# The final norm of a two-layer decoder step: squares inside the last product, and eight stores for one

## The chip, the cores and the metric

The kernel runs on one core of a Trainium2 chip. A core has a matrix engine (TensorE, PE in the profile; its weight loads are PEld), a vector engine (VectorE, DVE), an engine for functions of one tensor (ScalarE, ACT), a general engine (GpSimd, POOL) and an engine that here only issues transfers (SyncE, SP). Each runs its own list of instructions in order; they meet at semaphores. On-chip memory has 128 partitions (SBUF), TensorE adds up in PSUM, and 16 DMA engines move data between SBUF and DRAM. The metric is the device time of one execution in microseconds (us).

## The reference

One inference step of two layers over 512 prompt tokens and 8 x 8 sample tokens, with a model width of 1024. Only its end matters here:

```python
def rmsnorm(x, g):
    x32 = x.astype(jnp.float32)
    y = x32 * lax.rsqrt(jnp.mean(x32 * x32, axis=-1, keepdims=True) + EPS)
    return (y * g).astype(x.dtype)

def swiglu(xn, w_gate, w_up, w_down):
    return (jax.nn.silu(xn @ w_gate) * (xn @ w_up)) @ w_down
...
    x = x + swiglu(rmsnorm(x, g_ffn), w_gate, w_up, w_down)   # the last step of each layer
...
    y_prompt = rmsnorm(hp, g_final)
    y_sample = rmsnorm(hs, g_final)
```

So the last product of the kernel is the second half of `@ w_down` of layer 2, and behind it stands the final norm over the 1024 features of each token.

## The kernel before

The activations stay in SBUF as `XT`, 128 partitions x 8 blocks (`KB`) x 576 tokens (`NT`): feature 128k + p of a token lies in block k, partition p. A sum over features is therefore a sum over blocks (adds of whole blocks on DVE) and then over partitions, which TensorE does with a matrix of ones (`stats_of_x`, line 604).

**Products.** Weights come in units of 512 KB through `RAW`; ACT copies a unit into `WH`, rounded (`upper`), GpSimd makes the remainder `WL` (`rests`, line 1040), and TensorE multiplies hi x hi, hi x lo and lo x hi (`three`), so every 128 x 128 x 288 product is three matmuls on line 602. The list of each engine is written out by hand, and SP loads the units in order, three ahead.

**The last product** (stage `dn1`, layer 2) has 12 units. Three units make a pair of blocks of the output; after units 3, 6, 9 and 12 (counted from 1) DVE adds the two blocks to `XT` (line 2068), each add posting `gemm_evac`. ACT copies the units 2 to 11 in a loop, `upper(dn, i)`; the copy of unit i waits until TensorE is through with unit i - 2. In the first layer the same loop also prepares the next layer's first norm: at i = 5, 8 and 11 ACT squares the two blocks that are done (`square`, line 1093, into the two buffers of `SQ`) and makes a scaled copy of each; DVE adds the squares up in `RS` (`add_square`, line 1398; its first step is a copy, line 1402, the others are adds, line 1405) and makes a remainder of each block (`x_rest`, line 1395).

**The final norm** comes behind the last product, with signals of its own (`fin_sq`, `fin_used`, `fin_stat`, `fin_var`, `fin_sqrt`, `fin_ready`). ACT waits for all adds into `XT`, then squares eight blocks; DVE sums them into `RS`; TensorE sums over partitions with four matmuls on `ONES` and `RS`; DVE makes mean plus epsilon (line 2082), ACT the root, DVE the reciprocal (line 2084) and the eight scalings of `XT` by `g_final` and `RS` (line 2087). The last scaling releases SP, which stores all of `XT` in one transfer to `o["y"]` (line 593), waits until it has landed (`y_stored`) and ends. `o["y"]` is laid out as `XT`: 128 rows of 8 x 576 numbers.

Of the kernel before, what the change touches and what calls it, by code (L numbers as in the profile page):

```python
# [27 lines left out]
D = 1024  # L28
# [4 lines left out]
DEPTH = 2  # L33
KB = D // 128
# [8 lines left out]
EPS = 1e-6  # L43
# [17 lines left out]
U0, B0, UNITS, BLOCKS = {}, {}, 0, 0  # L61
SHARED = 2
for _name, _units, _blocks in STAGES:
    U0[_name], B0[_name] = UNITS, BLOCKS
    UNITS, BLOCKS = UNITS + _units, BLOCKS + _blocks
# [3 lines left out]
ACT = mybir.ActivationFunctionType  # L69
# [5 lines left out]
COL = {"kd": 0, "kds": 6, "half": 12, "batch": 14, "cd": 22, "cds": 25, "final": 28, "bd4": 36}  # L75
# [24 lines left out]
    "oh_ready": 8, "ol_ready": 8, "as_done": 4, "nmx_ready": 4, "p_exp": 4, "pn_ready": 4, "pt_done": 4,  # L100
    "pt_ready": 4, "pv_done": 8, "ah_ready": 8, "al_ready": 8, "xs_out": 4, "qz_ready": 2, "xt_done": 4,
    "xmx_ready": 4, "xexp_ready": 4, "xp_done": 4, "xpt_ready": 4, "xh2_ready": 4,
    "xl2_ready": 4, "gu_s": 22, "gu_h": 22, "hh_ready": 22, "hl_ready": 22, "fin_sq": 8, "fin_used": 8,
    "fin_stat": 1, "fin_var": 1, "fin_sqrt": 1, "fin_ready": 2, "qz_zero": 1,  "swap_done0": 192, "swap_done1": 192,
    "dve_step": 217, "act_step": 5, "pool_step": 18,
}
PER.update({f"piece_loaded{i}": 16 * (KV_AT.count(i) + MEM_AT.count(i)) for i in range(KV_SLOTS)})
# [24 lines left out]
def build(nc, t, o):  # L132

    ctx = ExitStack()
    with ctx:
        def sig(name, base=0):
            return Signal(nc, ctx, name, base)
# [17 lines left out]
        XT = place("XT", [128, KB, NT], r_x)  # L155
# [39 lines left out]
        RS, RSM = sb("RS", [128, NT]), sb("RSM", [128, NMEM])  # L195
# [46 lines left out]
        def halves(pair):  # L242

            return PS[:, 1024 * pair:1024 * pair + 1024].rearrange("p (h x) -> p h x", h=2)[:, :, 0:HALF]

        def two(ap):

            return ap.rearrange("p (h x) -> p h x", h=2)
# [163 lines left out]
        gu_h = sig("gu_h")  # L412
        hh_ready = sig("hh_ready")
        hl_ready = sig("hl_ready")
        fin_sq = sig("fin_sq")
        fin_used = sig("fin_used")
        fin_stat = sig("fin_stat")
        fin_var = sig("fin_var")
        fin_sqrt = sig("fin_sqrt")
        fin_ready = sig("fin_ready")  # L420
        swap_done = [sig(f"swap_done{i}") for i in range(2)]

# [10 lines left out]
        def _(sp):  # L433
# [5 lines left out]
            for l in range(DEPTH):  # L439
# [145 lines left out]
                for f in range(2):  # L585
# [3 lines left out]
                        sp.dma_start(VECS[:, 0:NVEC], t["vecs"][l + 1]).then_inc(vecs_loaded.sem, 16)  # L589
                    units(f"gu{f}", "w_gu", 4, 2 * FG, f)  # L590
                    units(f"dn{f}", "w_dn", 0, 12, f)
            sp.wait_ge(fin_ready.sem, 2)
            sp.dma_start(o["y"], XT[:, :, :]).then_inc(y_stored.sem, 16)

            sp.wait_ge(y_stored.sem, 16)
            for s in (*kout_stored, vout_stored, st_stored, sc_stored, conv_stored, m_stored):
                sp.wait_ge(s.sem, s.at(DEPTH, 0))

# [1 line left out]
        def _(pe):  # L600
# [3 lines left out]
            def stats_of_x(layer, n, used, done):  # L604

                pe.wait_ge(used.sem, used.at(layer, KB * (n + 1)))
                for h in range(2):
                    last = mm(bank(6 + h, 0, HALF), ONES[:, :], RS[:, h * HALF:h * HALF + HALF], True, True)
                last.then_inc(done.sem, 1)
# [416 lines left out]
                                                 WH[:, s, w], WL[:, s, w], hi, lo, k == 0, k == FG - 1)  # L1026
                            last.then_inc(unit_done.sem, 1)
            pe.wait_ge(gemm_evac.sem, gemm_evac.at(DEPTH, 0))
            stats_of_x(0, 0, fin_used, fin_stat)

        @block.gpsimd
        def _(pool):
# [41 lines left out]
        def _(act):  # L1074
            def do(out, in_, func, **kw):
                return nc.scalar.activation(out, in_, func, **kw)  # L1076
# [6 lines left out]
            for l in range(DEPTH):  # L1083
# [13 lines left out]
                def x_upper(name, k):  # L1097
                    do(XH[:, k, :], XT[:, k, :], ACT.Copy, scale=gain(name, k)).then_inc(xh_ready.sem, 1)
# [241 lines left out]
                for f in range(2):  # L1340
                    gu, dn = f"gu{f}", f"dn{f}"
                    for b in range(FG):
                        n = FG * f + b
                        upper(gu, 2 * b + 2)
                        act.wait_ge(gemm_evac.sem, gemm_evac.at(l, B0[gu] + 2 * b + 1))
                        do(FT[:, b % 2, :], FT[:, b % 2, :], ACT.Silu).then_inc(gu_s.sem, 1)
                        upper(gu, 2 * b + 3)
                        if f == 1 and b == 0:
                            act.wait_ge(unit_done.sem, unit_done.at(l, U0["dn0"] + 12))
                        act.wait_ge(gu_h.sem, gu_h.at(l, n + 1))  # L1350
                        do(HH[:, b, :], FT[:, 2 + b % 2, :], ACT.Copy).then_inc(hh_ready.sem, 1)
                    for i in range(SPLIT_SLOTS, 14 if f == 0 else 12):
                        upper(dn, i)
                        if f == 1 and l + 1 < DEPTH and i in (5, 8, 11):
                            act.wait_ge(vecs_loaded.sem, vecs_loaded.at(l + 1, 16))
                            for k in (2 * (i // 3) - 2, 2 * (i // 3) - 1):
                                act.wait_ge(gemm_evac.sem, gemm_evac.at(l, B0[dn] + k + 1))
                                square(0, k, l + 1)
                                x_upper("mix", k)
                    if f == 1 and l + 1 < DEPTH:  # L1360
                        upper(dn, 12)
                        for k in (KB - 2, KB - 1):
                            act.wait_ge(gemm_evac.sem, gemm_evac.at(l, B0[dn] + k + 1))
                            x_upper("mix", k)
                            square(0, k, l + 1)
                        upper(dn, 13)

            act.wait_ge(gemm_evac.sem, gemm_evac.at(DEPTH, 0))
            for k in range(KB):
                if k >= 2:  # L1370
                    act.wait_ge(fin_used.sem, fin_used.at(0, k - 1))
                do(SQ[:, k % 2, :], XT[:, k, :], ACT.Square).then_inc(fin_sq.sem, 1)
            act.wait_ge(fin_var.sem, fin_var.at(0, 1))
            do(RS[:, :], RS[:, :], ACT.Sqrt).then_inc(fin_sqrt.sem, 1)

        @block.vector
        def _(dve):
# [10 lines left out]
            for l in range(DEPTH):  # L1388
# [657 lines left out]
                for f in range(2):  # L2046
                    gu = f"gu{f}"
                    for b in range(FG):
                        n = FG * f + b
                        if n >= 2:  # L2050
                            dve.wait_ge(gu_h.sem, gu_h.at(l, n - 1))
                        block_done(gu, 2 * b)
                        tt(two(FT[:, b % 2, :]), halves(0), two(RS[:, :]), ALU.mult).then_inc(gemm_evac.sem, 1)  # L2053
                        block_done(gu, 2 * b + 1)
                        if n >= 2:
                            dve.wait_ge(hh_ready.sem, hh_ready.at(l, n - 1))
                            dve.wait_ge(hl_ready.sem, hl_ready.at(l, n - 1))
                        tt(two(FT[:, 2 + b % 2, :]), halves(1), two(RS[:, :]), ALU.mult).then_inc(gemm_evac.sem, 1)  # L2058
                        dve.wait_ge(gemm_evac.sem, gemm_evac.at(l, B0[gu] + 2 * b + 2))
                        dve.wait_ge(gu_s.sem, gu_s.at(l, n + 1))  # L2060
                        tt(FT[:, 2 + b % 2, :], FT[:, 2 + b % 2, :], FT[:, b % 2, :], ALU.mult).then_inc(gu_h.sem, 1)
                        if f == 1 and b == 0:
                            dve.wait_ge(unit_done.sem, unit_done.at(l, U0["dn0"] + 12))
                        dve.wait_ge(hh_ready.sem, hh_ready.at(l, n + 1))
                        tt(HL[:, b, :], FT[:, 2 + b % 2, :], HH[:, b, :].bitcast(f32), ALU.subtract).then_inc(hl_ready.sem, 1)  # L2065
                    for b in range(8):
                        dve.wait_ge(unit_done.sem, unit_done.at(l, U0[f"dn{f}"] + 3 * (b // 2) + 3))
                        tt(two(XT[:, b, :]), halves(b % 4), two(XT[:, b, :]), ALU.add).then_inc(gemm_evac.sem, 1)  # L2068
                        if f == 1 and l + 1 < DEPTH and b % 2 == 1:
                            for k in (b - 1, b):  # L2070
                                if b < KB - 1:
                                    add_square(l + 1, sq_ready, sq_used, 0, k)
                                x_rest(0, "mix", k, l + 1)
                                if b == KB - 1:
                                    add_square(l + 1, sq_ready, sq_used, 0, k)
                dve.wait_ge(gemm_evac.sem, gemm_evac.at(l, BLOCKS))

            for k in range(KB):
                add_square(0, fin_sq, fin_used, 0, k)
            dve.wait_ge(fin_stat.sem, fin_stat.at(0, 1))  # L2080
            sums = PS[:, 3072:4096].rearrange("p (h x) -> p h x", h=2)[:, :, 0:HALF]
            ts(two(RS[:, :]), sums, 1.0 / D, EPS, ALU.mult, ALU.add).then_inc(fin_var.sem, 1)
            dve.wait_ge(fin_sqrt.sem, fin_sqrt.at(0, 1))
            V_.reciprocal(RS[:, :], RS[:, :]).then_inc(fin_ready.sem, 1)
            dve.wait_ge(fin_ready.sem, fin_ready.at(0, 1))
            for k in range(KB):
                last = stt(XT[:, k, :], XT[:, k, :], COLS[:, COL["final"] + k:COL["final"] + k + 1], RS[:, :],
                           ALU.mult, ALU.mult)
            last.then_inc(fin_ready.sem, 1)

# [150 lines left out]
```

## Time and profile before

| what | value |
|---|---|
| time, median of 3 runs | 2143.83 us (2143.52 to 2144.51) |
| span of the profiled execution, first to last instruction | 2143.1 us |
| TensorE busy | 1998.0 us, 93% of the span |
| DVE / ACT / GpSimd busy | 891.7 / 596.3 / 672.8 us |
| mean granted TensorE clock | 0.969 |
| moved by DMA | 226.55 MB, mean 106 GB/s |

The span is measured inside one profiled execution; the time of a run also holds what lies around it, which is 0.7 us by these numbers; the profiled execution has no time of its own on record beside its span. All positions below are microseconds from the start of the span. A granted clock of 1.00 means 2.4 GHz, 0.50 means 1.2 GHz. Line 1076 is the helper through which ACT's instructions go, line 602 that of TensorE's matmuls.

### The profile page before, as it was taken

Reading aid. Unit: us, or ns where it says so; the run is one execution under the profiler, and the core shown is the slowest. Engines: PE = TensorE matmul, PEld = TensorE weight load, DVE = VectorE, ACT = ScalarE, POOL = GpSimd, SP = SyncE. Lnnn points to the kernel's source line nnn. Section 1 sums busy time; section 2 is a strip of 40 time slices with the busy share of each in tenths; the row PEclk is TensorE's granted clock in tenths of the full one; section 3 lists DMA queues with packets and bytes.
Section 4 is the critical chain, followed back from the end, with each engine's and each line's share of the span. In section 5 each row is a group of like instructions: output and inputs, shape, how many; then the busy total and the mean of one; then the engine's idle time right before and its main releaser. Section 6 shows DMA issues by size and latency. Waiting matters only on the chain.

```text
span 2143.1 us, 31940 instructions
## 1 busy us (share of the span) xinstructions
PE 1998.0 (93%) x13986; PEld 1859.5 (87%) x13986; DVE 891.7 (42%) x1268; ACT 596.3 (28%) x835; POOL 672.8 (31%) x322
## 2 busy tenths in 40 slices
PE   7999998699899999999999989968989999999994
PEld 7997775599699999999999968748977999999994
DVE  5527776432434320332344567753332433113313
ACT  4114521132333221222311164212333322222211
POOL 2333012333033344333333310143311333334341
PEclk9999899799999999999999989978999999999997
DMA  5422223534322222222343222245261222222221
GB/s 188 134 88 70 92 67 140 191 131 179 117 69 80 89 79 89 89 79 82 110 157 122 80 80 85 88 150 219 79 238 48 79 79 80 89 89 80 89 80 53
DMA packets 64114, 226.55 MB, mean 106 GB/s; under 512 B 10932, under 2 KB 13656, under 8 KB 61672
## 3 DMA queue, kind: packets, MB, share of 16 engines
q1 hardware_dynamic: 63976, 224.52, 30.0%
q8 instruction: 110, 1.80, 0.3%
q14 instruction: 28, 0.23, 0.0%
HBM read 207.19 MB, written 13.76 MB: 103 GB/s over the span
## 4 chain that ended last, share of the span: by engine, by line
PE 88%; DVE 7%; ACT 2%; issue 1%; POOL 1%; DMA 0%; DVEq 0%; ACTq 0%; SPq 0%
PE PS L602 87%; DVE CY L1563 1%; DVE XL L1395 1%; DVE CY L1564 1%; POOL VB L275 1%; DVE RS L1405 1%; PE PS L814 1%; ACT XH L1076 0%; ACT V L1076 0%; PE PS L867 0%; DVE VB L275 0%; DVE S L1990 0%; ACT PX L1076 0%; DVE GT L1578 0%; DVE CY L1558 0%
## 5 line engine op out<-in xcount | busy, mean ns | idle before, releaser
L1040 POOL TENSOR_TENSOR WL<-RAW,WH 128x1024 fp32r<-128x1024 f32 (+1 forms) x244 | 597.5, 2449 | 1112.5 <-ACT WH L1076 1112.5
L602 PE MATMUL PS<-XH,WH 128*128 128x288 f32 x2880 | 622.7, 298 | 32.2 <-DVE XL L1395 16.9
L602 PE MATMUL PS<-XL,WH 128*128 128x288 f32 x2880 | 618.3, 296 | 0.0
L602 PE MATMUL PS<-XH,WL 128*128 128x288 f32 x2880 | 617.9, 296 | 0.0
L1076 ACT ACTIVATE WH<-RAW 128x1024 fp32r<-128x1024 f32 x244 | 258.7, 1060 | 1018.4 <-PE PS L602 1011.1
L602 PEld LDWEIGHTS PS<-XH,WH 128*128 128x128 f32 x2880 | 466.0, 189 | 37.3 <-issue 16.6
L602 PEld LDWEIGHTS PS<-XL,WH 128*128 128x128 f32 x2880 | 465.7, 189 | 0.0
L602 PEld LDWEIGHTS PS<-XH,WL 128*128 128x128 f32 x2880 | 465.6, 189 | 0.0
L602 PE MATMUL PS<-HH,WH 128*128 128x288 f32 x704 | 151.1, 296 | 3.6 <-DVE FT L2058 3.6
L602 PE MATMUL PS<-HL,WH 128*128 128x288 f32 x704 | 150.8, 296 | 0.0
L602 PE MATMUL PS<-HH,WL 128*128 128x288 f32 x704 | 150.7, 296 | 0.0
L2058 DVE TENSOR_TENSOR FT<-PS,RS 128x576 f32<-128x576 f32 x44 | 33.3, 757 | 234.4 <-PE PS L602 234.4
L602 PEld LDWEIGHTS PS<-HH,WH 128*128 128x128 f32 x704 | 113.3, 189 | 4.4 <-DVE FT L2058 4.4
L602 PEld LDWEIGHTS PS<-HH,WL 128*128 128x128 f32 x704 | 113.4, 189 | 0.0
L602 PEld LDWEIGHTS PS<-HL,WH 128*128 128x128 f32 x704 | 113.4, 189 | 0.0
L2068 DVE TENSOR_TENSOR XT<-PS,XT 128x576 f32<-128x576 f32 x32 | 22.8, 752 | 217.4 <-PE PS L602 217.4
L2065 DVE TENSOR_TENSOR HL<-FT,HH 128x576 fp32r<-128x576 f32 x44 | 93.3, 2120 | 33.4 <-ACT HH L1076 33.4
L1061 POOL TENSOR_SCALAR S<-S 128x6 f32<-128x6 f32 (+3 forms) x30 | 5.9, 197 | 279.4 <-DVE S L1922 279.4
L1436 DVE TENSOR_TENSOR XT<-PS,XT 128x576 f32<-128x576 f32 x32 | 24.2, 757 | 160.4 <-PE PS L602 160.4
L2053 DVE TENSOR_TENSOR FT<-PS,RS 128x576 f32<-128x576 f32 x44 | 33.4, 758 | 92.2 <-PE PS L602 92.1
L602 PE MATMUL PS<-WH,XH 128*128 128x512 f32 x160 | 63.3, 395 | 8.8 <-ACT V L1076 5.3
L1076 ACT ACTIVATE KTT<-OC 128x384 f32<-128x384 f32 (+3 forms) x30 | 14.6, 487 | 197.0 <-DVE OC L1821 123.9
(249 smaller groups left out, 2193.6 us busy)
## 6 DMA issues: line engine op xcount, KB each, us to landing
RAW<-in_w_gu SPq DMA_DIRECT2D x88, 512.0 KB, 3.2
RAW<-in_w_dn SPq DMA_DIRECT2D x48, 512.0 KB, 3.2
RAW<-in_w_in SPq DMA_DIRECT2D x44, 512.0 KB, 3.4
KV<-in_cache_k SPq DMA_DIRECT2D x32, 512.0 KB, 7.7
KV<-in_cache_v SPq DMA_DIRECT2D x32, 512.0 KB, 5.3
MW<-in_w_xk SPq DMA_DIRECT2D x16, 512.0 KB, 4.2
RAW<-in_w_v SPq DMA_DIRECT2D x16, 512.0 KB, 3.3
RAW<-in_w_out SPq DMA_DIRECT2D x16, 512.0 KB, 6.1
```

The costliest lines, as they stand in the source:

```text
L275: return engine.tensor_tensor(VB[p][:, :, :, :], v.unsqueeze(2).broadcast_to([64, 2, DEC_B, 64]), m.unsqueeze(1).unsqueeze(3).broadcast_to ...
L602: return nc.tensor.matmul(out, lhsT=lhsT, rhs=rhs, start=start, stop=stop)
L814: last = nc.tensor.transpose(bank(KEY_BANK[s % 2], 128 * p, 128)[0:L], src, IDENT[:, :])
L1040: nc.gpsimd.tensor_tensor(WL[:, s, w], RAW[:, r, w], WH[:, s, w].bitcast(f32), ALU.subtract).then_inc(split_done.sem, 1)
L1076: return nc.scalar.activation(out, in_, func, **kw)
L1395: stt(XL[:, k, :], XT[:, k, :], gain(name, k), XH[:, k, :].bitcast(f32), ALU.mult, ALU.subtract).then_inc(xl_ready.sem, 1)
L1405: tt(RS[:, :], RS[:, :], SQ[:, k % 2, :], ALU.add).then_inc(used.sem, 1)
L1436: tt(two(XT[:, b, :]), halves(b % 2), two(XT[:, b, :]), ALU.add).then_inc(gemm_evac.sem, 1)
L2053: tt(two(FT[:, b % 2, :]), halves(0), two(RS[:, :]), ALU.mult).then_inc(gemm_evac.sem, 1)
L2058: tt(two(FT[:, 2 + b % 2, :]), halves(1), two(RS[:, :]), ALU.mult).then_inc(gemm_evac.sem, 1)
L2065: tt(HL[:, b, :], FT[:, 2 + b % 2, :], HH[:, b, :].bitcast(f32), ALU.subtract).then_inc(hl_ready.sem, 1)
L2068: tt(two(XT[:, b, :]), halves(b % 4), two(XT[:, b, :]), ALU.add).then_inc(gemm_evac.sem, 1)
```

## The change

Blocks 0 to 5 of the last layer's result are squared inside the last product, at the places of the loop at which the first layer does it (behind the copies of units 5, 8 and 11), and DVE adds these squares after the second XT add of each pair; only blocks 6 and 7 stay behind the product, each waiting for its own add. The final norm uses the signals of the other norms (`sq_ready`, `sq_used`, `stat_done`, `rs_var`, `rs_sqrt`, each counted on from the two layers) and its own five go. Each of the eight scalings posts `fin_ready`, and SP stores block k as soon as it is scaled: eight transfers of 288 KB (128 rows of 2304 bytes, 18432 bytes apart in DRAM).

```diff
-            sp.wait_ge(fin_ready.sem, 2)
-            sp.dma_start(o["y"], XT[:, :, :]).then_inc(y_stored.sem, 16)
-
-            sp.wait_ge(y_stored.sem, 16)
+            for k in range(KB):
+                sp.wait_ge(fin_ready.sem, k + 2)
+                sp.dma_start(o["y"][:, k, :], XT[:, k, :]).then_inc(y_stored.sem, 16)
+
+            sp.wait_ge(y_stored.sem, 16 * KB)
...
             pe.wait_ge(gemm_evac.sem, gemm_evac.at(DEPTH, 0))
-            stats_of_x(0, 0, fin_used, fin_stat)
+            stats_of_x(DEPTH, 0, sq_used, stat_done)
...
+                        elif f == 1 and l + 1 == DEPTH and i in (5, 8, 11):
+                            for k in (2 * (i // 3) - 2, 2 * (i // 3) - 1):
+                                act.wait_ge(gemm_evac.sem, gemm_evac.at(l, B0[dn] + k + 1))
+                                square(0, k, DEPTH)
...
-            act.wait_ge(gemm_evac.sem, gemm_evac.at(DEPTH, 0))
-            for k in range(KB):
-                if k >= 2:
-                    act.wait_ge(fin_used.sem, fin_used.at(0, k - 1))
-                do(SQ[:, k % 2, :], XT[:, k, :], ACT.Square).then_inc(fin_sq.sem, 1)
-            act.wait_ge(fin_var.sem, fin_var.at(0, 1))
-            do(RS[:, :], RS[:, :], ACT.Sqrt).then_inc(fin_sqrt.sem, 1)
+            for k in (KB - 2, KB - 1):
+                act.wait_ge(gemm_evac.sem, gemm_evac.at(DEPTH - 1, BLOCKS - KB + k + 1))
+                act.wait_ge(sq_used.sem, sq_used.at(DEPTH, k - 1))
+                do(SQ[:, k % 2, :], XT[:, k, :], ACT.Square).then_inc(sq_ready.sem, 1)
+            act.wait_ge(rs_var.sem, rs_var.at(DEPTH, 1))
+            do(RS[:, :], RS[:, :], ACT.Sqrt).then_inc(rs_sqrt.sem, 1)
...
+                        if f == 1 and l + 1 == DEPTH and b % 2 == 1 and b < KB - 1:
+                            for k in (b - 1, b):
+                                add_square(DEPTH, sq_ready, sq_used, 0, k)
...
-            for k in range(KB):
-                add_square(0, fin_sq, fin_used, 0, k)
-            dve.wait_ge(fin_stat.sem, fin_stat.at(0, 1))
+            for k in (KB - 2, KB - 1):
+                add_square(DEPTH, sq_ready, sq_used, 0, k)
+            dve.wait_ge(stat_done.sem, stat_done.at(DEPTH, 1))
...
             for k in range(KB):
-                last = stt(XT[:, k, :], XT[:, k, :], COLS[:, COL["final"] + k:COL["final"] + k + 1], RS[:, :],
-                           ALU.mult, ALU.mult)
-            last.then_inc(fin_ready.sem, 1)
+                stt(XT[:, k, :], XT[:, k, :], COLS[:, COL["final"] + k:COL["final"] + k + 1], RS[:, :],
+                    ALU.mult, ALU.mult).then_inc(fin_ready.sem, 1)
```

## Rows read from the trace of the kernel before

**Rows 1.** Busy time of each engine by stretch (instructions in brackets), last product and tail.
```profile
core 0: us, PE busy (x) PEld busy (x) DVE busy (x) ACT busy (x) POOL busy (x), PEclk, DMA share, GB/s
...
2095.80:2113.40 17.60, 17.57 (x132) 17.33 (x131) 1.42 (x2) 2.12 (x2) 4.77 (x2) 1.00 0.00 1
...
2122.30:2124.60 2.30, 2.26 (x4) 1.14 (x4) 0.01 (x1) 0.15 (x1) 0.00 (x0) 0.50 0.00 0
```

**Rows 2.** Chain of waits, tail: start, duration, engine, tile and line.
```profile
2113.41 1.43 DVE XT L2068 x2
...
2114.87 0.69 ACT SQ L1076
...
2121.39 0.77 DVE RS L1405
...
2122.30 2.27 PE PS L602 x4
...
2129.89 0.82 DVE XT L2087
```

**Rows 3.** Timeline of DVE, tail: start, duration of all, instruction; idle time before it.
```profile
2095.81 1.42 DVE L2068 TENSOR_TENSOR XT<-PS,XT 128x576 f32<-128x576 f32 x2 [16.18 <-PE PS L602]
...
2129.89 5.92 DVE L2087 SCALAR_TENSOR_TENSOR XT<-XT,COLS,RS 128x576 f32<-128x576 f32 x8
```

**Rows 4.** Busy time by stretch: a quarter of the first layer's last product.
```profile
1047.90:1065.50 17.60, 17.60 (x135) 17.60 (x134) 6.05 (x6) 5.67 (x7) 7.18 (x3) 1.00 0.26 88
```

**Rows 5.** Timeline of DVE: first layer's last product, and second layer's input projection.
```profile
1056.07 2.50 DVE L1405 TENSOR_TENSOR RS<-RS,SQ 128x576 f32<-128x576 f32 x1 [6.70 <-ACT SQ L1076]
...
1065.54 1.42 DVE L2068 TENSOR_TENSOR XT<-PS,XT 128x576 f32<-128x576 f32 x2 [4.85 <-PE PS L602]
...
1067.88 0.75 DVE L1405 TENSOR_TENSOR RS<-RS,SQ 128x576 f32<-128x576 f32 x1
...
1133.96 2.14 DVE L1500 TENSOR_TENSOR SW<-SW,SIN 128x576 f32<-128x576 f32 x1 [1.30 <-DMA SW<-KT]
```

**Rows 6.** Timeline of ACT, both last products and the tail.
```profile
1066.33 0.78 ACT L1076 ACTIVATE XH<-XT,VECS 128x576 fp32r<-128x576 f32 x1 [4.47 <-DVE XT L2068]
1067.02 0.67 ACT L1076 ACTIVATE SQ<-XT 128x576 f32<-128x576 f32 x1
...
2102.27 1.06 ACT L1076 ACTIVATE WH<-RAW 128x1024 fp32r<-128x1024 f32 x1 [5.34 <-PE PS L602]
...
2121.16 1.28 ACT L1076 ACT_TABLE_LOAD   x1
```

**Rows 7.** Busy time by stretch: where the granted clock falls (PEclk, third from last).
```profile
2117.40:2117.60 0.20, 0.00 (x0) 0.00 (x0) 0.20 (x1) 0.20 (x1) 0.00 (x0) 1.00 0.00 0
2117.60:2117.80 0.20, 0.00 (x0) 0.00 (x0) 0.20 (x1) 0.09 (x1) 0.00 (x0) 0.50 0.00 0
```

**Rows 8.** Timeline of TensorE: the same four matmuls amid a product.
```profile
1071.74 1.13 PE L602 MATMUL PS<-RS,ONES 128*128 128x288 f32 x4
```

**Rows 9.** DMA issues by line: KB each, median us from issue to landing.
```profile
out_y<-XT SPq DMA_DIRECT2D x1, 2304.0 KB, 6.9
...
out_s_stm<-SCM SPq DMA_DIRECT2D x1, 520.0 KB, 2.7
...
SW<-KT SPq DMA_DIRECT2D x4, 72.0 KB, 2.9
```

**Rows 10.** Timeline of SP: start and duration of an issue.
```profile
1070.10 1.25 SPq L483 DMA_DIRECT2D GRESET<-in_greset  x1
...
1129.55 0.51 SPq L497 DMA_DIRECT2D SW<-KT  x1
...
2135.84 0.34 SPq L593 DMA_DIRECT2D out_y<-XT  x1
```

**Rows 11.** DMA packets and share of 16 engines, 1076.7 to 1080.5.
```profile
DMA packets 734, 1.50 MB, mean 394 GB/s; under 512 B 219, under 2 KB 219, under 8 KB 726
...
q1 hardware_dynamic: 734, 1.50, 100.8%
```

More of the change, by code:

```diff
@@ L102 @@
     "xmx_ready": 4, "xexp_ready": 4, "xp_done": 4, "xpt_ready": 4, "xh2_ready": 4,
-    "xl2_ready": 4, "gu_s": 22, "gu_h": 22, "hh_ready": 22, "hl_ready": 22, "fin_sq": 8, "fin_used": 8,
-    "fin_stat": 1, "fin_var": 1, "fin_sqrt": 1, "fin_ready": 2, "qz_zero": 1,  "swap_done0": 192, "swap_done1": 192,
+    "xl2_ready": 4, "gu_s": 22, "gu_h": 22, "hh_ready": 22, "hl_ready": 22, "fin_ready": 9, "qz_zero": 1,  "swap_done0": 192, "swap_done1": 192,
     "dve_step": 217, "act_step": 5, "pool_step": 18,
@@ L414, in build @@
         hl_ready = sig("hl_ready")
[L415 to L419, printed above, removed]
         fin_ready = sig("fin_ready")
@@ L2076, in _ @@
                 dve.wait_ge(gemm_evac.sem, gemm_evac.at(l, BLOCKS))
-            for k in range(KB):
-                add_square(0, fin_sq, fin_used, 0, k)
-            dve.wait_ge(fin_stat.sem, fin_stat.at(0, 1))
+            for k in (KB - 2, KB - 1):
+                add_square(DEPTH, sq_ready, sq_used, 0, k)
+            dve.wait_ge(stat_done.sem, stat_done.at(DEPTH, 1))
             sums = PS[:, 3072:4096].rearrange("p (h x) -> p h x", h=2)[:, :, 0:HALF]
-            ts(two(RS[:, :]), sums, 1.0 / D, EPS, ALU.mult, ALU.add).then_inc(fin_var.sem, 1)
-            dve.wait_ge(fin_sqrt.sem, fin_sqrt.at(0, 1))
+            ts(two(RS[:, :]), sums, 1.0 / D, EPS, ALU.mult, ALU.add).then_inc(rs_var.sem, 1)
+            dve.wait_ge(rs_sqrt.sem, rs_sqrt.at(DEPTH, 1))
             V_.reciprocal(RS[:, :], RS[:, :]).then_inc(fin_ready.sem, 1)
```

## Prediction

> **What bounds the kernel now.** I read the busy time by stretch first. In the last quarter of the last product (2095.8 to 2113.4 us) TensorE is busy 17.57 of 17.60 us at a granted clock of 1.00, so up to 2113.4 only the matmuls count; after that it works once more, for four matmuls at a clock of 0.50 [rows 1]. Then the chain of waits, which shows the tail as one line: two adds into XT, the first square, the adds that build the sum of squares (the last at 2121.39), the matmuls that sum over partitions, and, behind mean, root and reciprocal, eight scalings from 2129.89 on [rows 2]; the store follows at 2135.84 [rows 10]. Everything between 2113.41 and the end, 29.7 us, is serial, and the change works there alone. The DVE timeline shows when DVE is free before that: before the pair of XT adds at 2095.81 it sat idle for 16.18 us, and the eight scalings take 5.92 us, which with 0.82 us for one of them is (5.92 - 0.82) / 7 = 0.73 us from start to start [rows 2, 3]. The profiled execution has a span of 2143.1 us; the runs have a median of 2143.83, so 0.7 us lie around the span. I work in the time of the span and add 0.7.
>
> **Part 1: squares of blocks 0 to 5 move into the product.** After the weight copies of units 5, 8 and 11, ACT makes two squares each, and DVE adds them after XT adds 1, 3 and 5. The first layer's last product already does this, with a scaled copy and a subtraction per block on top. There TensorE is busy 17.60 of 17.60 us in a quarter that holds two such squares and their adds (one of two that I looked at, both the same) [rows 4], no shorter or longer than the quarters of the last layer (1.42 us of XT adds and 16.18 of idle time, 17.60) [rows 3], though a DVE add in it took as much as 2.50 us [rows 5]. In the last product ACT idles 5.34 us before a weight copy such as that at 2102.27; two squares (0.67 us each) fit [rows 6]. A pair of adds, at worst 2.50 + 0.75 = 3.25 us, fits into DVE's 16.18 us. GpSimd, which makes the low weight parts, gets no work and is released by the same copy, which the squares follow. So the cost is 0. If that cover were gone, it would be 3 x 1.34 = 4.0 us by ACT's squares, or 3 x 3.25 = 9.8 us by DVE's adds: these are the upper bounds. The squares of blocks 4 and 5 come behind the copy at 2102.27, so they and their adds are over some 7 us before 2113.4.
>
> What is left in the tail is blocks 6 and 7. In the first layer ACT's next instruction starts 0.79 us after such a pair of XT adds (1065.54 to 1066.33) [rows 5, 6], so square 6 runs 2114.20 to 2114.89, while the second XT add ends. Square 7 needs that add (2114.84) and starts at 2114.87, where the first square starts now. Add 6 starts at about 2114.98, add 7 one add's pace later (0.86 us: 0.77 and the wait for its own predecessor), at 2115.84. The last add now starts at 2121.39 and the sum over partitions at 2122.30, 0.91 us later [rows 2]; so the new sum starts at 2115.84 + 0.91 = **2116.75, 5.55 us earlier**. The table load that ACT now makes behind its last square (2121.16, 1.28 us) [rows 6] would run from 2115.6 to 2116.9; the root is not due before 2118.7, so it stays hidden.
>
> **A side effect: the sum over partitions.** It takes 2.27 us now [rows 2], at a granted clock of 0.50, the 1.2 GHz level [rows 1]. The same four matmuls in the middle of work, at 1.00 (2.4 GHz), took 1.13 us [rows 8]; behind a wait I take 1.2. The clock row says when it falls: granted 1.00 up to 2117.6 and 0.50 from there, 4.2 us after the product [rows 7]. The new sum starts 0.85 us before that moment instead of 4.7 us behind it, and its work breaks the idle stretch. Gain: 0 if the clock is already low, 0.7 if it falls in the middle, **1.07** if it holds; I take 1.07, as the row is nearest to that. The Trainium skill (TensorE: Matmul & The Clock Gate, section on the HAM clock gate) says that the clock monitor runs freely, so that the moment of a change differs from run to run; by that rule the fall could come before 2116.75 in some executions, and the gain would be 0. This trace shows one fall only at this place.
>
> **Mean, root, reciprocal, scalings** keep their form and their durations. They shift by 5.55 + 1.07 = 6.62 us. Each scaling now posts a semaphore; two XT adds, each with a post of its own, take 1.42 us together [rows 3], so nothing is added. The first scaling ends at 2129.89 + 0.82 - 6.62 = 2124.1, the last at 2135.81 - 6.62 = 2129.2 [rows 2, 3].
>
> **Part 2: eight stores of 288 KB for one of 2304 KB.** Now SP issues the store at 2135.84, and it lands 6.9 us later, at 2142.74 [rows 9, 10]; 0.4 us follow. The new ones are released one by one from 2124.1 on at 0.73 us, and only the last stands behind the last scaling. Its own cost: no row shows a 288 KB store alone. A store of 520 KB landed in 2.7 us [rows 9]. Against the 2304 KB store that is 4.2 us for 1784 KB, 2.35 us per 1000 KB, so a fixed part of 2.7 - 1.22 = 1.48 us, and 1.48 + 0.68 = 2.16 us for 288 KB. The rows get shorter, 2304 bytes for 18432. A stretch full of short packets moved 394 GB/s at full engines (1.50 MB in 734 packets, 219 of them tiny, so 2.9 KB in the mean for the rest) [rows 11]; by that a 288 KB store takes 0.75 us of all engines. At 0.73 us of pace the backlog at the last is 7 x 0.02 = 0.14 us. So the last lands 2.16 + 0.14 = 2.3 us after its issue, for 6.9: **4.6 us earlier**. SP issues: 0.34 us for the store now [rows 10], under 0.73; the dearest row is 1.25 us, a 288 KB load in a full queue, which would be the bottleneck (below).
>
> The Trainium skill speaks against this part (DMA: Bandwidth & Descriptors, Anatomy of one DMA): each transfer has a fixed cost of about 2.0 us, and only at some 860 KB is half of its time data. By its fit the last store would take about 2.7 us (estimate from that page), 0.5 us more than from the rows, and the whole gain is at risk if the fixed part is paid eight times in a row. In this trace the fixed part is 1.48 us and transfers overlap, as the next part shows.
>
> **Sum.** 5.55 + 1.07 + 4.6 = 11.2 us; span 2131.9, time 2143.83 - 11.2 = **2132.6 us** (-0.52%). The own range of this case is 2131.4 to 2133.5 (0.3 for the fixed part of a store, 0.5 for the spread of the runs).
>
> **Rivals.**
> *The clock is low for the sum.* All as above without 1.07: 2133.7. For it: the moment is seen once only. Against: 0.85 us of margin.
> *The stores are the bottleneck.* SP needs 1.25 + 0.04 us for each, as for the 288 KB load at 1070.10 [rows 10]. Last issue at 2124.1 + 7 x 1.29 = 2133.1, landing 0.9 + 2.16 later, 0.4 and 0.7 behind: 2137.3. Against: there two large transfers stood ahead in the queue; a 72 KB copy with rows as short cost 0.51 us, under the pace [rows 10].
> *The squares hold up the product* by one of the two bounds: 2136.6 (4.0 us) or 2142.4 (9.8 us). Against: rows 4.
> *The transfers run one after another*, so the split gives back what it takes: 2124.1 + 8 x 2.16 + 0.4 + 0.7 = 2142.5, no measurable change.
> *Slower*: the same serial order, but each store at the 2.9 us that the 72 KB copies took [rows 9]: 2124.1 + 23.2 + 1.1 = 2148.4, 0.21% slower; it decides from 2.86 us per store on. Against both: of four such copies the first was issued at 1129.55 and the DVE multiplication that needs all began at 1133.96, 4.4 us later [rows 5, 10], not 4 x 2.9 = 11.6.
>
> **How the numbers follow.** Forecast 0.66; low clock 0.15; stores the bottleneck, wholly or in part (2133.5 to 2138), 0.10; product held up 0.03 (two thirds of it still faster); serial without change 0.04; serial and slower 0.02. What a measurement here tells from no change is about 0.2%, 4.3 us. Faster: 0.66 + 0.15 + 0.10 + 0.02 = 0.93; same 0.04 + 0.01 = 0.05; slower 0.02. The range reaches from 2130.5 (the forecast's lower end, with 0.9 for a clock or a store better than the rows) to 2136.0, which takes in the low clock and half of the third case and leaves out about 2 in 10.
>
> **What the new profile would show.** Squares and adds of blocks 0 to 5 at about 2068, 2086 and 2103, with XT adds still 17.6 us apart and the product's end at 2113.4; if not, part 1's cover failed. Two squares behind 2113.4 and the sum at 2116.7; a granted clock of 1.00 and 1.2 us for it, or 0.50 and 2.3. Eight issues on SP 0.73 us apart, the first at 2124.1, each landing in about 2.2 us. Issues further apart than the scalings, or landings that grow from store to store, would show the third case; landings two or more us apart, the serial ones. I would be wrong above all if a store of short rows into a destination with 18432 bytes from row to row is far slower than the row of 394 GB/s.

## The result and the profile after

The changed kernel took 2133.13 us (median of 4 runs, 2132.61 to 2133.96), the kernel before 2144.17 us beside it (4 runs): a ratio of 0.9947, 95% interval 0.9935 to 0.9959, 11.0 us less. The forecast was 2132.6. The span of the profiled execution is 2130.8 us; before it was 2143.1.

The chain of waits of the changed kernel, from the end of the last product on (start, duration, engine, tile and line; line numbers have moved by a few):

```profile
2112.02 0.77 DVE XT L2066
2112.79 0.02 issue
2112.81 0.64 ACT SQ L1071
...
2113.58 0.77 DVE RS L1403
...
2114.44 0.77 DVE RS L1403
2115.21 0.14 issue
2115.35 1.45 PE PS L597 x4
...
2122.12 0.82 DVE XT L2088
```

It answers to [rows 2]. There the last pair of XT adds started at 2113.41 and the sum over partitions at 2122.30, 8.89 us later; here 2112.02 and 2115.35, 3.33 us. Two squares and two adds are left where there were eight of each. The first store and the scalings, on the timelines of DVE and SP, and the transfers by line and the packets in the last 9 us:

```profile
2122.12 5.92 DVE L2088 SCALAR_TENSOR_TENSOR XT<-XT,COLS,RS 128x576 f32<-128x576 f32 x8
...
2122.96 5.44 SPq L588 DMA_DIRECT2D out_y<-XT  x8
```
```profile
DMA packets 1152, 2.36 MB, mean 265 GB/s; under 512 B 128, under 2 KB 128, under 8 KB 1152
...
out_y<-XT SPq DMA_DIRECT2D x8, 288.0 KB, 2.3
```

The scalings take 5.92 us as in [rows 3], each with a post of its own. The first store starts 0.84 us behind the start of the first scaling, all eight issues lie within 5.44 us, and a store lands in 2.3 us, for 6.9 in [rows 9]. The work inside the product, busy time by stretch, then the timelines of ACT and DVE around one pair of squares, and below them the same weight copy of ACT in the kernel before:

```profile
2060.50:2078.10 17.60, 17.60 (x135) 17.60 (x134) 4.37 (x5) 4.33 (x5) 7.16 (x4) 1.00 0.28 91
2078.10:2095.70 17.60, 17.60 (x135) 17.60 (x134) 4.67 (x5) 4.33 (x5) 7.16 (x4) 1.00 0.21 65
```
```profile
2084.25 1.24 ACT L1071 ACTIVATE SQ<-XT 128x576 f32<-128x576 f32 x2
2089.68 1.06 ACT L1071 ACTIVATE WH<-RAW 128x1024 fp32r<-128x1024 f32 x1 [4.19 <-PE PS L597]
...
2084.95 3.35 DVE L1403 TENSOR_TENSOR RS<-RS,SQ 128x576 f32<-128x576 f32 x2 [6.70 <-ACT SQ L1071]
```
```profile
2091.07 1.06 ACT L1076 ACTIVATE WH<-RAW 128x1024 fp32r<-128x1024 f32 x1 [5.34 <-PE PS L602]
```

TensorE (the first number behind the length) is busy for all of 17.60 us, as in [rows 4]; ACT still idles 4.19 us after its two squares, waiting for TensorE, where it idled 5.34 us before the same copy in the kernel before.

Set against each other, from the start of the last XT adds to the end of the span:

| term | before | after | gain | forecast |
|---|---|---|---|---|
| to the start of the sum | 8.89 | 3.33 | 5.56 | 5.55 |
| sum over partitions | 2.27 | 1.45 | 0.82 | 1.07 |
| mean, root, reciprocal, scalings | 11.24 | 11.24 | 0 | 0 |
| end of scalings to the end of the span | 7.3 | 2.8 | 4.5 | 4.6 |
| all | 29.7 | 18.8 | 10.9 | 11.2 |

The two spans differ by 12.3 us, 1.4 more than this tail: the product itself ended that much earlier in the trace after. That comes from a place early in the program that the change does not touch, as the last section shows. The 11.0 us of the runs have an interval of 8.8 to 13.9 us, so the terms are judged by the tail in the trace.

### The profile page after: what moved, and what is told of

Read it like the earlier page. It is cut to its first block, busy times and chain, and to the rows that moved or that the text cites. A ratio compares the mean times of both kernels' runs of the same rounds, so it can differ in the third digit from the quotient of the medians.

```text
span 2130.8 us, 31954 instructions
## 1 busy us (share of the span) xinstructions
PE 1996.9 (94%) x13986; PEld 1859.1 (87%) x13986; DVE 899.7 (42%) x1268; ACT 595.6 (28%) x835; POOL 672.1 (32%) x322
## 4 chain that ended last, share of the span: by engine, by line
PE 89%; DVE 7%; ACT 2%; issue 1%; POOL 1%; DMA 0%; DVEq 0%; ACTq 0%; SPq 0%
PE PS L597 87%; DVE CY L1561 1%; DVE XL L1393 1%; DVE CY L1562 1%; POOL VB L274 1%; PE PS L809 1%; ACT XH L1071 1%; ACT V L1071 0%; PE PS L862 0%; DVE VB L274 0%; DVE RS L1403 0%; DVE S L1988 0%; ACT PX L1071 0%; DVE GT L1576 0%; DVE CY L1556 0%
```

## The experiments

The measure in all of them is the stretch from the start of the last XT adds to the end of the span, 29.7 us before and 18.8 after. It leaves out what happens earlier, which differs by up to 2.7 us between the traces. The edits are shown against the changed kernel, that of the stores alone against the kernel before.

### The squares alone

```diff
-            for k in range(KB):
-                sp.wait_ge(fin_ready.sem, k + 2)
-                sp.dma_start(o["y"][:, k, :], XT[:, k, :]).then_inc(y_stored.sem, 16)
+            sp.wait_ge(fin_ready.sem, KB + 1)
+            sp.dma_start(o["y"], XT[:, :, :]).then_inc(y_stored.sem, 16)
...
```

> The change with its single store put back: squares of blocks 0 to 5 inside the product, one store of 2304 KB after the last scaling. Theory (the two parts act one after the other, so their gains add): from the last pair of XT adds to the end 29.7 us of before less 5.6 for the squares and 0.8 for the sum's clock, 23.3 us; 6.4 us less than before, some 0.30%. The store lands 6.9 us after its issue, as before. Rival (the parts overlap, and the eight stores already hide what the squares save, or the other way round): 9 us or more, or 4 us or less.

2137.22 us (7 runs) against 2143.65 (17 runs of before), ratio 0.9973 [0.9962, 0.9984]: 6.4 us less. The last XT adds start at 2113.68 and the span ends at 2137.0, 23.3 us. Its sum over partitions and its store:

```profile
2117.01 1.43 PE PS L596 x4
```
```profile
out_y<-XT SPq DMA_DIRECT2D x1, 2304.0 KB, 6.9
```

### The stores alone

```diff
-            sp.wait_ge(fin_ready.sem, 2)
-            sp.dma_start(o["y"], XT[:, :, :]).then_inc(y_stored.sem, 16)
+            for k in range(KB):
+                sp.wait_ge(fin_ready.sem, k + 2)
+                sp.dma_start(o["y"][:, k, :], XT[:, k, :]).then_inc(y_stored.sem, 16)
...
-                last = stt(XT[:, k, :], XT[:, k, :], COLS[:, COL["final"] + k:COL["final"] + k + 1], RS[:, :],
-                           ALU.mult, ALU.mult)
-            last.then_inc(fin_ready.sem, 1)
+                stt(XT[:, k, :], XT[:, k, :], COLS[:, COL["final"] + k:COL["final"] + k + 1], RS[:, :],
+                    ALU.mult, ALU.mult).then_inc(fin_ready.sem, 1)
```

> The kernel before with the eight stores alone; all eight squares stay behind the product. Theory (gains add): the sum over partitions stays at 2.27 us and clock 0.50, the last store lands 2.3 us after its issue for 6.9; from the last pair of XT adds to the end 29.7 - 4.6 = 25.1 us; 4.6 us less than before, 0.21%. Rival (the gains overlap): 8 us or more, or 2 us or less.

2139.37 us (11 runs) against 2143.65, ratio 0.9982 [0.9973, 0.9991]: 4.3 us less. From 2113.10 to 2138.3 it is 25.2 us, 4.5 less than before. The sum is that of the kernel before, the stores are those of the kernel after:

```profile
2121.99 2.27 PE PS L603 x4
```
```profile
out_y<-XT SPq DMA_DIRECT2D x8, 288.0 KB, 2.3
```

So the parts act one after the other: 6.4 + 4.3 = 10.7 us by the runs, 6.4 + 4.5 = 10.9 by the traces, and the whole change gave 11.0 and 10.9. The rival, that one part hides what the other saves, is out by the traces, where the two gains add up to that of the whole. The runs alone are less sharp: their intervals are 3.4 to 8.1 us for the squares and 1.9 to 5.8 us for the stores.

### Two stores for eight

```diff
-            for k in range(KB):
-                sp.wait_ge(fin_ready.sem, k + 2)
-                sp.dma_start(o["y"][:, k, :], XT[:, k, :]).then_inc(y_stored.sem, 16)
+            for k in range(0, KB, 4):
+                sp.wait_ge(fin_ready.sem, k + 5)
+                sp.dma_start(o["y"][:, k:k + 4, :], XT[:, k:k + 4, :]).then_inc(y_stored.sem, 16)
...
```

> The change with two stores of 1152 KB (blocks 0 to 3, 4 to 7) for eight of 288 KB. Theory (what counts is how much data stands behind the last scaling): the last store lands 1.48 + 2.35 x 1.15 = 4.2 us after its issue, 1.9 us later than the 2.3 of eight stores; from the last pair of XT adds to the end 18.8 + 1.9 = 20.7 us. Rival (the fixed part of each store and the short rows cost something, so that fewer and longer stores are as good): within 0.5 us of the 18.8 us of eight stores, or less.

2134.79 us (4 runs), ratio to before 0.9957 [0.9944, 0.9971]. From 2111.94 to 2132.6 it is 20.7 us, 1.9 more than with eight stores, and a store lands as worked out:

```profile
out_y<-XT SPq DMA_DIRECT2D x2, 1152.0 KB, 4.2
```

The end is set by what stands behind the last scaling: 2304 KB, 1152 KB and 288 KB there give 6.9, 4.2 and 2.3 us. By the traces eight stores are better than two by 1.9 us; the intervals of the runs overlap, and four stores were not tried.

### Sixteen stores

```diff
-                sp.dma_start(o["y"][:, k, :], XT[:, k, :]).then_inc(y_stored.sem, 16)
+                for h in (slice(0, HALF), slice(HALF, NT)):
+                    sp.dma_start(o["y"][:, k, h], XT[:, k, h]).then_inc(y_stored.sem, 16)
...
```

> The change with two stores of 144 KB (half the tokens, rows of 1152 bytes) for each scaled block. Theory (the last store's own data is 0.3 us less, but SP issues two in 2 x 0.38 = 0.76 us, which is now over the pace of the scalings, 0.73): last issue 0.5 us later, its landing 1.8 us for 2.3, 18.9 us from the last pair of XT adds to the end, the same as eight. Rival (rows of 1152 bytes slow the engines down, so that a queue builds up): landings that grow from store to store, 19.5 us or more.

One execution, 2136.78 us; from 2114.42 to 2135.0 it is 20.6 us, 1.8 more than with eight stores, and 1.7 more than I expected. All issues on the line (duration in ns, least, median and most; first and last start), and their landings:

```profile
L589 SPq DMA_DIRECT2D out_y<-XT x16: 343/453/460, 2125.4 to 2132.7; - x16
...
DMA to landing us min/median/max: 1.8/1.9/1.9
```

The rival is out, as the landings do not grow: all lie between 1.8 and 1.9 us. The theory named the right engine and the wrong size: an issue cost 0.45 us (median; 0.33 with eight stores), and the pitch is (2132.7 - 2125.4) / 15 = 0.49 us, where I had taken 0.38. Two of them are 0.97 us for 0.73 us of scaling; the last is issued 2.3 us after the last scaling ended (2130.4). So the rival of the prediction, SP as the bottleneck, is real from here on. Why an issue takes 0.12 us longer for half blocks stays open.

### Stores in turn

```diff
                 sp.wait_ge(fin_ready.sem, k + 2)
+                if k:
+                    sp.wait_ge(y_stored.sem, 16 * k)
                 sp.dma_start(o["y"][:, k, :], XT[:, k, :]).then_inc(y_stored.sem, 16)
```

> The change with each store issued only when the one before it has landed: the serial rival of the prediction, made on purpose. Theory (the split gains only because the stores overlap; one alone takes 2.2 us from issue to landing): eight of some 2.25 us, 18.0 us from the first issue, which comes 10.9 us after the last pair of XT adds; with 0.4 us behind, 29.3 us to the end, where the kernel before has 29.7: no measurable change against it from the whole edit's stores and squares. Rival (a store that runs alone lands sooner, in 1.5 us or less): under 24 us.

2142.90 us (10 runs) against 2145.19 (15 runs of before), ratio 0.9991 [0.9981, 1.0]; from 2114.55 to 2143.0 it is 28.5 us. The waits of SP (us in total, times, longest), and the transfers:

```profile
SPq L589 <- DMA out_y<-XT: 12.2, 7, 1.8
SPq L134 <- DMA out_y<-XT: 1.5, 1, 1.5
```
```profile
out_y<-XT SPq DMA_DIRECT2D x8, 288.0 KB, 2.1
```

Seven waits of 1.74 us between the stores put the end 9.7 us later than in the changed kernel (28.5 to 18.8) and eat almost all of both parts' gain. A store alone lands in 2.1 us; overlapped with the others, as in the changed kernel, it takes 0.2 us more. The tail is 0.8 us shorter than the 29.3 expected. This is the serial rival with its price: 2142.5 in the prediction, 1.3 us under the kernel before as it stood there, and 2142.9 here, 2.3 us under the runs beside it.

### Three times the squares

Before each square of blocks 0 to 5, two more of the same block into places that nothing reads afterwards.

```diff
...
+                                do(idle[2 * k], XT[:, k, :], ACT.Square)
+                                do(idle[2 * k + 1], XT[:, k, :], ACT.Square)
                                 square(0, k, DEPTH)
```

> The change with two more squares of the same block, into unused places, before each square of blocks 0 to 5 inside the product (no result uses them): ACT gets 12 x 0.62 = 7.4 us more work there. Theory (idle time of ACT covers it): three groups of some 3.7 us in gaps of 5.34 us, XT adds still 17.60 us apart, 18.8 us from the last pair to the end, the time of the change. Rival (the squares hold up the weight copies, and with them the product, a little already): quarters longer than 17.60 us, up to 2.5 us each.

2132.84 us (4 runs), ratio to before 0.9949 [0.9935, 0.9962]; from 2113.17 to 2132.0 it is 18.8 us. Busy time of a quarter, and ACT's next weight copy behind six squares:

```profile
2078.00:2095.60 17.60, 17.60 (x134) 17.60 (x133) 3.54 (x5) 6.63 (x9) 7.18 (x3) 1.00 0.26 88
```
```profile
2090.83 1.06 ACT L1071 ACTIVATE WH<-RAW 128x1024 fp32r<-128x1024 f32 x1 [1.89 <-PE PS L597]
```

ACT's idle time falls from 4.19 to 1.89 us and TensorE does not notice. The cover on ACT holds three times the squares, so the upper bound of 4.0 us was never near. DVE's adds were not multiplied; that they cost nothing as they are is read from the full quarters of the changed kernel.

### TensorE kept at work up to the sum

```diff
+            pe.wait_ge(gemm_evac.sem, gemm_evac.at(DEPTH - 1, BLOCKS - 2))
+            for n in range(5):
+                mm(bank(0, 0, 256), ONES[:, :], RD[:, 0:2, :], True, True)
             pe.wait_ge(gemm_evac.sem, gemm_evac.at(DEPTH, 0))
             stats_of_x(DEPTH, 0, sq_used, stat_done)
```

> The change with five matmuls of constants (ones by a decay table, result unused) on TensorE between the product's end and the sum over partitions, some 2.5 us in a gap of 3.4 us. Theory (the sum of 1.45 us is the 1.13 us of a full clock plus what it loses when the granted clock falls 0.85 us into it, and the fall comes from TensorE having done nothing before): granted clock 1.00 through the sum, sum 1.1 to 1.2 us, 18.5 us from the last pair of XT adds to the end for 18.8. Rival (the sum takes 1.45 us for another reason, its start behind a wait or its operands): sum 1.4 us or more, 18.8 us or more.

One execution, 2133.97 us; from 2113.53 to 2132.1 it is 18.6 us. One call of `mm` leaves two matmuls in the trace, so the five calls are ten there, and the four matmuls of the sum are two calls. The filler starts with the product's end and runs until 2115.65, so TensorE is idle for 1.2 us before the sum, where it was idle for 3.4 us in the changed kernel. Its timeline of TensorE:

```profile
2113.33 2.32 PE L597 MATMUL PS<-RD,ONES 128*128 128x256 f32 x10
2116.86 1.21 PE L597 MATMUL PS<-RS,ONES 128*128 128x288 f32 x4 [1.21 <-DVE RS L1406]
```

The sum over partitions by stretch, in the changed kernel around the moment at which the clock falls, and in this one as a whole (PEclk is third from last):

```profile
2116.00:2116.20 0.20, 0.20 (x3) 0.10 (x1) 0.00 (x0) 0.00 (x0) 0.00 (x0) 0.99 0.00 0
2116.20:2116.40 0.20, 0.20 (x2) 0.00 (x0) 0.00 (x0) 0.00 (x0) 0.00 (x0) 0.50 0.00 0
```
```profile
2116.86:2118.08 1.22, 1.21 (x4) 0.65 (x4) 0.00 (x0) 0.11 (x1) 0.00 (x0) 1.00 0.00 0
```

In the changed kernel the clock falls from 2.4 to 1.2 GHz 0.85 us into the sum, and the rest runs at half speed; with the filler it stays, and the sum takes 1.22 us for 1.45. The 0.23 us are the clock's.

### The sum of blocks 6 and 7 on TensorE

```diff
-            pe.wait_ge(gemm_evac.sem, gemm_evac.at(DEPTH, 0))
-            stats_of_x(DEPTH, 0, sq_used, stat_done)
+            pe.wait_ge(gemm_evac.sem, gemm_evac.at(DEPTH - 1, BLOCKS - 2))
+            pe.wait_ge(sq_used.sem, sq_used.at(DEPTH, KB - 2))
+            for h in range(2):
+                mm(bank(h, 0, HALF), ONES[:, :], RS[:, h * HALF:h * HALF + HALF], True, False)
+            for k in (KB - 2, KB - 1):
+                pe.wait_ge(sq_ready.sem, sq_ready.at(DEPTH, k + 1))
+                for h in range(2):
+                    last = mm(bank(h, 0, HALF), ONES[:, :], SQ[:, k % 2, h * HALF:h * HALF + HALF], False, k == KB - 1)
+            last.then_inc(stat_done.sem, 1)
...
-            for k in (KB - 2, KB - 1):
-                add_square(DEPTH, sq_ready, sq_used, 0, k)
...
-            sums = PS[:, 3072:4096].rearrange("p (h x) -> p h x", h=2)[:, :, 0:HALF]
+            sums = PS[:, 0:1024].rearrange("p (h x) -> p h x", h=2)[:, :, 0:HALF]
```

> The change without DVE's last two adds: TensorE adds up the sum over partitions in PSUM from three pieces, the sum of blocks 0 to 5 right behind the product, square 6 and square 7 each as it is made. Theory (the two adds and TensorE's wait for them are on the path; a pair of these matmuls costs 1.13 to 1.2 us at full clock): the piece of square 7 ends 3.8 us after the start of the last XT pair for 4.8 now; 17.8 us from there to the end for 18.8; 1.0 us less time than the change, 2132. Rival (the third pair costs what the add saves, or the clock falls under it): 18.5 us or more.

2131.56 us (5 runs) against 2145.19, ratio 0.9937 [0.9924, 0.9951]; from 2111.81 to 2129.7 it is 17.9 us. TensorE behind the product:

```profile
2111.61 1.13 PE L597 MATMUL PS<-RS,ONES 128*128 128x288 f32 x4
2113.34 2.21 PE L597 MATMUL PS<-SQ,ONES 128*128 128x288 f32 x8 [0.59 <-ACT SQ L1078]
```

The pieces of squares 6 and 7 end 3.75 us after the start of the last XT adds, for 4.78 in the changed kernel. 0.9 us of the tail goes, so this version beats both kernels in the trace. By the runs it can't be told from the changed kernel, as the intervals overlap.

## Why the prediction was right

**Squares inside the product, 5.55 us, at no cost.** Measured 5.56. The cover was read from the first layer's product [rows 4], which does more at the same places; the full quarters of the changed kernel bear it out, and the tripled squares show room to spare on ACT. The bounds of 4.0 and 9.8 us did not come into play, though adds on DVE took as long as there: two of them 3.35 us together.

**The sum's clock, 1.07 us.** Measured 0.82; here the mechanism was right in part only. The sum started 0.85 us before the fall, as forecast, and gained by what it did before it. But its work did not break the idle stretch: the clock fell as long after the product as before, and the last 0.6 us of the sum ran at the 1.2 GHz level. The prediction gave 0.7 for this middle case and took the case in which the clock holds. The filler, which left 1.2 us of idle time before the sum for 3.4, did keep the clock at 1.00, and the sum then took the 1.2 us of the forecast. The rule of the Trainium skill that was weighed (TensorE: Matmul & The Clock Gate, the section on the HAM clock gate: the moment of a change varies from run to run) is not borne out at this place: in all eight traces without more work on TensorE in the tail the fall came 4.1 to 4.3 us after the start of the last XT adds. At the place in the last section the clock did differ from trace to trace.

**Eight stores, 4.6 us.** Measured 4.5. A store lands in 2.3 us as worked out, 0.2 us more than alone, where I had 0.14 us of backlog. The two stores of 1152 KB landed in 4.2 us by the same line through the rows of 520 and 2304 KB. The Trainium skill (DMA: Bandwidth & Descriptors, Anatomy of one DMA) gives 2.0 us of fixed cost, by which 288 KB would take 2.7 us (an estimate from that page), and a store alone took 2.1; the measurement decides. That section is about transfers issued from GpSimd, and these are issued from SP, which the prediction did not say. The fear that the fixed part is paid eight times came true only where each store waits for the one before it: there the gain is almost gone.

**The time around the span** was wrong, without effect on the difference. I set the span 2143.1 against a median of other executions and read 0.7 us. In the execution that was profiled after, it is 2132.61 - 2130.8 = 1.8 us, and so it is in nearly all runs that have both numbers (2.0 to 3.1 us in a few). The forecast of the span (2131.9) missed by 1.1 us for another reason: the product ended 1.4 us earlier, and the tail gained 0.3 us less. The forecast of the time missed by 0.5: 0.2 is gain that did not come, and 0.3 is the median of the kernel before, 2143.83 then and 2144.17 beside the changed kernel. That it comes this near is partly luck, as the runs of either kernel differ by more than that among themselves.

**The rivals.** The low clock came for a part of the sum. The stores as bottleneck did not come with eight, and did with sixteen. The serial order did not come by itself; made on purpose it gave its price.

## What to carry to other kernels

In a serial tail, look for what does not depend on the last result: the inputs of six of the eight squares were ready up to 53 us before the tail began, and the engines that square and add them stood idle for 3.7 us or more at a time beside the bottleneck. A result that is stored in one piece costs its whole transfer behind the last instruction; cut at the pace at which it is made, only the last piece and the fixed part (1.5 us here, worked out from stores of two sizes) are left, as long as one issue takes less time than one piece (0.33 against 0.73 us; at 0.97 against 0.73 the gain was smaller). Read the gain in the tail's own stretch of the trace: there each term was found again to 0.3 us, while the runs scatter by more than 1 us.

## What was not expected of the hardware

The end of the product, before the tail begins, lay between 2111.8 and 2114.6 us in ten traces, without a reason in the edits. A piece of it shows early, in the first layer, in a stretch before which TensorE had little work (0.45 us in the 3 us before it in the kernel before, 0.67 in the changed one). The kernel before, then the changed one:

```profile
196.00:200.00 4.00, 4.00 (x12) 3.09 (x11) 1.39 (x3) 1.34 (x3) 0.00 (x0) 0.59 0.42 135
```
```profile
196.00:200.00 4.00, 4.00 (x19) 3.27 (x18) 1.16 (x3) 2.67 (x4) 0.41 (x1) 1.00 0.42 135
```

In the one the granted clock is low for most of these 4 us (0.59 in the mean), in the other it stays at 1.00, and seven matmul records more lie in the stretch. The three traces without this dip (the changed kernel, two stores, the sum on TensorE) have the three earliest ends, 2111.8 to 2112.0; the seven with it end between 2113.1 and 2114.6. Sixteen stores, stores in turn and the filler differ from the changed kernel behind the last product alone and have the dip too, so the edits don't decide it. What it costs is read from two instructions of GpSimd in a row, one on either side, in the kernel before and in the changed one:

```profile
193.28 2.35 POOL L1040 TENSOR_TENSOR WL<-RAW,WH 128x1024 fp32r<-128x1024 f32 x1 [4.83 <-ACT WH L1076]
201.40 2.40 POOL L1040 TENSOR_TENSOR WL<-RAW,WH 128x1024 fp32r<-128x1024 f32 x1 [5.77 <-ACT WH L1076]
```
```profile
193.06 2.35 POOL L1035 TENSOR_TENSOR WL<-RAW,WH 128x1024 fp32r<-128x1024 f32 x1 [4.83 <-ACT WH L1071]
199.59 2.40 POOL L1035 TENSOR_TENSOR WL<-RAW,WH 128x1024 fp32r<-128x1024 f32 x1 [4.19 <-ACT WH L1071]
```

From start to start it is 8.12 us with the dip and 6.53 us without, 1.6 us; the two other traces without it have 6.51 and 6.54 us. The changed kernel's trace is 0.2 us ahead at the first of these, 1.8 at the second and 1.4 at the end of the product. So the dip accounts for the 1.4 us, and they are not counted for the change. Why the clock dips in some executions, and why the seven ends with the dip still differ by up to 1.4 us, stays open.
